# The input x fetched in two halves, and two weight pieces split before the activations

**Profiler page.** The page is one execution under the profiler, slowest core; times in us unless marked ns, Lnnn a source line. Parts: engine busy times, 40 slices in busy tenths (PEclk is TensorE's granted clock), DMA queues, the critical chain, the costliest instruction groups (busy, mean ns, idle before and its releaser), DMA issues.

```text
span 1295.4 us, 20718 instructions
## 1 busy us (share of the span) xinstructions
PE 890.0 (69%) x8789; PEld 605.7 (47%) x8789; DVE 376.9 (29%) x893; ACT 329.6 (25%) x692; POOL 13.3 (1%) x29
## 2 busy tenths in 40 slices
PE   7988986465566566565879779755755656365576
PEld 5977754233334233243669657433423334233345
DVE  5756532010112111111654564310111101110135
ACT  6654341010001001000755654200100110010026
POOL 1000000000000000000000000000000000000000
PEclk9989999797879788798979889997978879887898
DMA  9833689999999999999964335899999999999981
GB/s 352 296 143 130 229 362 428 427 424 429 427 427 424 427 427 427 427 426 403 359 216 163 130 130 208 348 427 427 429 428 429 429 429 429 429 427 427 426 348 49
DMA packets 58187, 457.36 MB, mean 353 GB/s; under 512 B 9321, under 2 KB 11905, under 8 KB 33537
## 3 DMA queue, kind: packets, MB, share of 16 engines
q1 hardware_dynamic: 55344, 453.37, 85.1%
q10 hardware_dynamic: 2768, 2.88, 0.8%
HBM read 455.19 MB, written 1.05 MB: 352 GB/s over the span
## 4 chain that ended last, share of the span: by engine, by line
PE 45%; DMA 41%; DVE 6%; ACT 4%; issue 2%; SPq 0%; DVEq 0%; ACTq 0%
DMA ring<-in_moe_w_up_dram 39%; PE pb L1596 11%; PE pb L1360 8%; PE pb L1340 7%; PE pb L1612 4%; PE pb L1567 4%; PE acc L1379 3%; PE acc L1621 3%; DMA ring<-in_ple_w_gate_dram 2%; DVE work L1142 1%; DVE work L1147 1%; ACT work L773 1%; DVE w_lo L403 1%; DVE hT_lo L924 1%; PE pb L1661 1%
## 5 line engine op out<-in xcount | busy, mean ns | idle before, releaser
L1596 PE MATMUL pb<-ring,work 128*32 128x256 f32 x3968 | 292.4, 459 | 245.5 <-DMA ring<-in_moe_w_up_dram 244.6
L1596 PEld LDWEIGHTS pb<-ring,work 128*32 128x32 f32 x3968 | 160.2, 131 | 371.9 <-issue 328.9
L1612 PE MATMUL pb<-ring,work 128*32 128x256 f32 x2048 | 123.8, 382 | 77.0 <-DVE work L1147 75.6
L1142 DVE TENSOR_TENSOR work<-work,pb 128x128 f32<-128x128 f32 x64 | 23.7, 371 | 514.2 <-ACT work L773 514.2
L773 ACT ACTIVATE work<-pb 128x128 f32<-128x128 f32 x64 | 17.7, 277 | 489.8 <-PE pb L1596 489.8
L403 DVE TENSOR_TENSOR w_lo<-ring,w_hi 128x512 fp32r<-128x512 f32 x176 | 114.8, 691 | 66.7 <-ACT w_hi L394 66.5
L1612 PEld LDWEIGHTS pb<-ring,work 128*32 128x32 f32 x2048 | 64.9, 109 | 135.8 <-DVE work L1147 78.2
L394 ACT ACTIVATE w_hi<-ring 128x512 fp32r<-128x512 f32 x176 | 104.4, 631 | 90.8 <-PE pb L1340 41.1
L778 ACT ACTIVATE work<-pb 32x256 f32<-32x256 f32 x128 | 47.7, 373 | 184.6 <-PE pb L1612 183.1
L1151 DVE COPY work<-pb 32x256 f32<-32x256 f32 x128 | 54.3, 424 | 136.0 <-PE pb L1612 135.2
L1621 PE MATMUL acc<-work 128*128 128x512 f32 x128 | 58.7, 601 | 17.3 <-DVE work L1151 17.3
(11 more groups left out here) (229 smaller groups left out, 916.3 us busy)
## 6 DMA issues: line engine op xcount, KB each, us to landing
ring<-in_moe_w_down_dram SPq DMA_DIRECT2D x64, 2048.0 KB, 28.4
ring<-in_moe_w_gate_dram SPq DMA_DIRECT2D x62, 2048.0 KB, 32.4
ring<-in_moe_w_up_dram SPq DMA_DIRECT2D x62, 2048.0 KB, 34.4
ring<-in_a_w_in_dram SPq DMA_DIRECT2D x7, 2048.0 KB, 16.9
ring<-in_ple_w_gate_dram SPq DMA_DIRECT2D x4, 2048.0 KB, 17.3
ring<-in_w_kv_dram SPq DMA_DIRECT2D x4, 2048.0 KB, 25.8
ring<-in_a_w_o_dram SPq DMA_DIRECT2D x2, 2048.0 KB, 18.8
parked<-in_moe_w_gate_dram SPq DMA_DIRECT2D x2, 2048.0 KB, 13.3
```

The source lines that it names most:

```text
L1142: dve.tensor_tensor(hid.rearrange("p (c a) -> p a c", c=COLS), silu.rearrange("p (a c) -> p a c", c=COLS), pb[:, 2, P:2 * P].rearrange("p ...
L1596: last = pe.matmul(pb[SLOTS * g:SLOTS * g + SLOTS, 2, 0:256], xg[:, c, at:at + SLOTS], both[:, :, cut:cut + P], start=c == 0, stop=c == NC ...
L1612: last = pe.matmul(pb[SLOTS * g:SLOTS * g + SLOTS, 3, 0:256], hidT[:, SLOTS * c:SLOTS * c + SLOTS], ring[:, s_down, cut:cut + 256], start= ...
```

**Timings so far.**

| | before |
|---|---|
| median of 3 runs | 1298.13 us |
| lowest and highest run | 1297.55 and 1302.13 us |
| the profiled execution: its time | 1297.17 us |
| the profiled execution: span of the core | 1295.4 us |
| TensorE busy, share of the span | 890.0 us, 69% |
| VectorE busy | 376.9 us, 29% |
| ScalarE busy | 329.6 us, 25% |
| chain that ended last: TensorE, DMA | 45%, 41% |
| one w_hi piece on ScalarE, one w_lo piece on VectorE, mean | 0.631 and 0.691 us |
| issue to landing of the two 1 MB halves of block 0, median | 6.1 us |
| issue to landing of x (1 MB) | 5.0 us |

**Computes.**

```python
def rmsnorm(x, g):
    xf = x.astype(jnp.float32)
    y = xf * lax.rsqrt(jnp.mean(xf * xf, axis=-1, keepdims=True) + EPS)
    return (y * g.astype(jnp.float32)).astype(x.dtype)

def hgrn2_mixer(h, lb, w_in, out_norm):
    proj = h @ w_in
    q, f_logit, i_val, og = jnp.split(proj, 4, axis=-1)
    ...

def reference(x, ...):
    ...
        h = rmsnorm(x, norm_mix[i])
        if i < N_A_LAYERS:
            mix = hgrn2_mixer(h, lower_bounds[i], a_w_in[i], a_out_norm[i]) @ a_w_o[i]
    ...
        x = x + mix
        x = x + hier_moe(rmsnorm(x, norm_ffn[i]), ...)
```

**Modification.** x is fetched by two DMAs, one for each tile of 128 tokens, each with a semaphore of its own; ScalarE squares each tile and TensorE injects each tile behind its own wait. The first two pieces of weight block 0 are split before the activations: on ScalarE between the root and turned_high, on VectorE between the norm and turned_low. The other six pieces stay where they were.

```diff
-            sp.dma_start(xs[:], x[0].rearrange("(t p) d -> p t d", p=P)).then_inc(x_in, 16)
+            for t in range(NT):
+                sp.dma_start(xs[:, t], x[0].rearrange("(t p) d -> p t d", p=P)[:, t]).then_inc(x_in[t], 16)
...
-            act.wait_ge(x_in, 16)
-            squares(xs, hn[:].rearrange("p t c q -> p t (c q)"))
+            for t in range(NT):
+                act.wait_ge(x_in[t], 16)
+                act.activation(hn[:].rearrange("p t c q -> p t (c q)")[:, t], xs[:, t], ACT.Square,
+                               accum_out=ssq[:, t:t + 1]).then_inc(sq_done, 1)
             roots(0)
+            high(act, ("a", 0), (0, 1))
...
             act.wait_ge(small_in, 16 * 6)
             turned_high(0)
 
-            high(act, ("a", 0), range(PIECES))
+            high(act, ("a", 0), range(2, PIECES))
...
             norm(0, xs)
+            low(dve, ("a", 0), (0, 1))
             dve.wait_ge(small_in, 16 * 6)
             turned_low(0)
-            low(dve, ("a", 0))
+            low(dve, ("a", 0), range(2, PIECES))
...
-            pe.wait_ge(x_in, 16)
+            pe.wait_ge(x_in[0], 16)
             inject(tiles=(0,))
             transposes_by_feature(0)
+            pe.wait_ge(x_in[1], 16)
             inject(tiles=(1,)).then_inc(injected, 1)
```

More of the change, by code:

```diff
@@ L245, in build @@
         pb = ctx.enter_context(nc.psum_tensor("pb", [P, 4, BANK], F32))
-        x_in, small_in, route_in, late_in = sem("x_in"), sem("small_in"), sem("route_in"), sem("late_in")
+        x_in = [sem(f"x_in{t}") for t in range(NT)]
+        small_in, route_in, late_in = sem("small_in"), sem("route_in"), sem("late_in")
         p_in = sem("p_in")
```

**Effect.** Run time stayed within half a per cent, down by 0.24%.

| | before | after |
|---|---|---|
| median of 22 runs | 1298.24 us | 1295.16 us |
| lowest and highest run | 1294.4 and 1302.48 us | 1290.7 and 1298.83 us |
| the profiled execution: its time | 1297.17 us | 1293.02 us |
| the profiled execution: span of the core | 1295.4 us | 1291.3 us |
| TensorE busy | 890.0 us | 887.6 us |

The ratio after to before is 0.9976, with a 95% interval of 0.9967 to 0.9986: 3.1 us less, between 1.8 and 4.3 us (each share of 1298.24). That is within half a per cent, and the forecast of 1296.8 us with its range of 1293.8 to 1300.2 us holds it; the gain is about twice the 1.4 us of the sum.

The account below looks back on a forecast made before the run. The prediction took a chain of waits in the first 17 us to bound the start: 1.9 us won less 0.5 us for the extra issue gives 1.4 us, so 1296.8 us, range 1293.8 to 1300.2 us.

Parts of the forecast that it names:

- the 1.4 us of the sum: Start of the kernel: 1.9 us won by the earlier projection, less 0.5 us for the extra issue, 1.4 us earlier.
- The kernel is bound at its start by a chain of waits: First 17 us: waits bind, not an engine; projection starts at 17.32 us, released by w_lo made after all eight hT_lo.
- The two pieces fit in the idle time of ScalarE and VectorE: Before hT_lo and hT_hi: about 1.4 us on VectorE in 2.23 us idle, 1.3 us on ScalarE in 3.71 us.
- the 10.8 us of the estimate: Weight fetch at the start: the first half lands near 10.8 us, both copies end near 12 us, before hT_hi can start.
- The 6.1 us from issue to landing: First weight half: issued at about 4.7 us, it takes about 6.1 us to land.
- the way to the other side: Weight half lands after 12.9 us, ScalarE waits ahead of hT_hi, start moves back 1 to 2 us; about 1299.8 us.
- The projection then starts at 15.4 to 15.5 us: First projection: needs four hT_lo and the second tile's injection, ending at 15.4 us; starts 1.9 us earlier than 17.3.
- The extra issue of 0.46 us: DMA issue ahead of the small loads: a second issue for x pushes all behind it by 0.5 us.
- its 3.45 us from issue to landing: Last small load, in the chain: 3.45 us long, it releases the first transpose.
- The 15.0 us for hT_lo: Ahead of the first projection: the four of eight hT_lo it needs are there at 15.0 us.
- The gain reaches the end: Expert stage: runs at the DMA's rate, fetches start once dense pieces are split, so the 1.4 us should reach the end.

**Why the time came out as it did.**

The change makes the kernel 3.1 us faster (1.8 to 4.3 us; 1295.16 against 1298.24 us), and the main cause is that TensorE begins the first projection about 2.7 us earlier: at 14.72 and 14.27 us in two traces of the kernel after, at 17.32 and 17.12 us in two of the kernel before. Most of this, 2.25 us, is the wait for w_lo: in the four traces in which hT_lo set the start, the projection began 1.71 to 1.72 us after the first part of hT_lo did, which in the two traces of before would have been 15.07 and 14.87 us. Another 0.3 us is that the last small load, and with it the first transpose, came sooner (7.05 and 6.92 us against 7.27 and 7.33), and the last 0.15 us is that TensorE reached its full pace sooner in the traces of the kernel after, at a moment that differs between executions of one kernel. What follows moves with the start. With the two weight pieces split early but x in one DMA, the start was 15.26 us and the kernel 3.8 us faster (1.6 to 5.8), so in the measured times nothing can be put down to the halves of x; their 0.3 us shows in the traces alone. With x in halves but the pieces in their old place, the start was 16.62 us and no gain could be measured (ratio 0.9995 to 1.0029). With the pieces early and x in four DMAs, the start was 15.23 us and the gain of 1.4 us not clear of noise (ratio 0.9974 to 1.0004). With the whole change and the split of the activations held back by 2.9 us on ScalarE by six dead copies, the start was 17.59 us and the time that of before (ratio 0.999 to 1.0029).

The prediction had 1.4 us, and a time of 1296.8 us. Its range, 1293.8 to 1300.2 us, is twice as wide as the gain, so that the time fell inside it says little of the sum. Step by step:

- *The kernel is bound at its start by a chain of waits, and the w_lo piece behind all eight hT_lo ends it.* Right: with this wait removed, that is with the pieces split early and x in one DMA, the start came 2.06 us earlier than in the first trace of before.
- *The two pieces fit in the idle time of ScalarE and VectorE.* Right: 1.18 and 0.89 us of idle time are left behind them. The weight half was there sooner than the 10.8 us of the estimate: ScalarE took it up at 9.72 us, 5.1 us after its issue at 4.58. The 6.1 us from issue to landing had been the median over the two halves of the block, which in the kernel before took 5.0 and 7.3 us. So the way to the other side, a half that lands later than 12.9 us and holds up hT_hi, was far off.
- *The projection then starts at 15.4 to 15.5 us: four parts of hT_lo are there at 15.0 us, and the injection of the second tile, which ends at 15.4, comes last.* This step missed in what comes last, and by 0.3 to 0.4 us in size. In both traces of the kernel after, the weight load of the projection sat idle for 0.58 and 0.57 us and was released by hT_lo; the projection started 0.25 us ahead of the modelled end of the injection, which is the end that the step had used. The 15.0 us for hT_lo, which it had set aside, was the term to go by. Only in the trace with the pieces split early and x in one DMA, where the transposes took 3.00 us, did the injection come last.
- *The extra issue of 0.46 us pushes the small loads, and with them the start, back by 0.5 us.* This is the step that failed, by its sign. The last small load was issued 0.39 us later (4.08 against 3.69), but the sum kept its 3.45 us from issue to landing, and these fell to 2.84 us. With x in one DMA the first transpose, which needs this load, started at 7.27, 7.33 and 7.19 us in three traces; with x in two, at 7.05, 6.92, 6.57 and 6.65 us. The means are 7.26 and 6.80, so the issue that should have cost 0.5 us won 0.5 us, and 0.3 us in the kernel after itself. The term was mis-sized by 0.8 to 1.0 us, most of the difference between 1.4 and 2.7 us; the 0.3 to 0.4 us of the step above is nearly all the rest. What the issue did push is the weights: ScalarE could take up the first half at 9.20 us with x in one DMA and at 9.72 us in the kernel after, which was off the path. With x in four DMAs the load was issued another 0.94 us later and flew 2.73 us, and the first transpose fell back to 7.89 us, so more issues do not go on winning. Why the load flew less behind two DMAs isn't shown. In all eight traces it landed behind x, 1.3 us after ScalarE had taken up the last of x where x came in one DMA and 0.8 to 1.0 us where it came in two, so a wait in the queue fits; but ScalarE took up the last of x at 5.86 and 5.87 us in the kernel before and at 6.05 and 5.81 us in the kernel after, so it isn't that x was out of the way sooner.
- *The gain reaches the end, as the experts run at the rate of the DMA.* Right in the medians, which differ by 3.1 us where the starts differ by 2.7. The profiled pair can't show it: its lead was 4.17 us at the first gather of the experts and 4.1 us at the end of the span, but in eight traces the way from there to the end took 1119.6 to 1122.7 us, so that the two agree is partly luck.

The profiled pair overstates the change: 4.1 us of span, where the medians differ by 3.1. Of the 4.17 us at the first gather, 2.6 are the start and 1.6 a stretch of 3 us in which TensorE ran at 1.2 instead of 2.4 GHz in the one execution and not in the other. Four traces of kernels with a late first projection (16.6 us or later) had three such extra stretches and four with an early one had three as well, at other places, though both of the changed kernel itself had none. So it isn't shown that the change prevents it. What bears on it: at 18 to 21 us the stretch was seen in two of three traces in which TensorE had been idle for 1.95 us or more just before the first projection, and in none of the five in which it had been idle for 1.40 us or not at all; the change takes this idle time away. The medians leave 0.4 us, with an uncertainty of over 1 us, for such an effect. It stays open.

Among the rules of the Trainium skill, the page "DMA: Bandwidth & Descriptors", section "Queues, rings and completion order", says that a DMA engine's descriptors are consumed in ring order and that a semaphore increment lands only after every earlier write of that engine. The traces agree: in all eight the last small load, issued behind x, landed 0.8 to 1.3 us after ScalarE had taken up the last of x.

**What to carry to other kernels.**

When a small load is on the path at the start of a kernel, don't take its time from issue to landing over from another arrangement of what is ahead of it in the queue: here it fell from about 3.4 us to between 2.4 and 2.8 us when the DMA ahead was cut in two, more than the 0.4 us of the further issue, and with four there was nothing more to win. Where an engine does independent work behind a wait in its program order (here the split of a weight that had been in for some 6 us), moving it ahead of the wait costs nothing as long as the idle time holds it, and what it saves is the distance to the next operation that can end the wait, read as a time on the engine that waits: here from 17.32 us to the 15.07 us at which hT_lo would have released it. For TensorE read it off the weight load, as the end of a matmul is modelled. With a gain of 0.2%, compare the trace's milestones one by one and not its span, since a clock stretch of 1.5 us falls in one execution and not in the next, and the last 1120 us alone scattered by 3 us.

**What was not expected of the hardware.**

With x in two DMAs bytes move sooner, but x is complete no sooner. The windows of the kernel before, and then of the kernel after, have DMA share and GB/s in their last two columns:

```profile
...
2.00:2.50 0.50, 0.00 (x0) 0.00 (x0) 0.00 (x0) 0.26 (x2) 0.50 (x3) 1.00 0.10 8
2.50:3.00 0.50, 0.00 (x0) 0.00 (x0) 0.00 (x0) 0.02 (x1) 0.50 (x6) 1.00 0.76 287
```

```profile
...
2.00:2.50 0.50, 0.00 (x0) 0.00 (x0) 0.00 (x0) 0.26 (x2) 0.50 (x3) 1.00 1.14 213
2.50:3.00 0.50, 0.00 (x0) 0.00 (x0) 0.00 (x0) 0.02 (x1) 0.50 (x6) 1.00 0.78 205
```

Both first DMAs are issued at 0.80 us, the second half of x at 1.25 us. From 2.0 to 2.5 us the queue moves 8, 49 and 82 GB/s in the three traces with x in one DMA, and 188 to 262 GB/s in the four with x in two. But ScalarE takes up x, and then the second half of x, at about the same time in the kernel before and after:

```profile
...
5.86 1.06 ACT L579 ACTIVATE hn<-xs 128x1024 f32<-128x1024 f32 x1 [3.33 <-DMA xs<-in_x_dram]
```

```profile
...
6.05 1.06 ACT L635 ACTIVATE hn<-xs 128x1024 f32<-128x1024 f32 x1 [0.23 <-DMA xs<-in_x_dram]
```

The runs don't show why.

TensorE's first work runs at half its later pace while the granted clock in the records reads 1.00, as in this window of the kernel before:

```profile
...
7.00:18.00 11.00, 8.78 (x31) 4.96 (x32) 7.78 (x19) 6.85 (x18) 0.00 (x0) 1.00 1.05 392
```

The four matmuls that inject the first tile took 3.78 us, the same four of the second tile 1.88 us. The pace changed at a moment that differed between executions, during the transposes or just before them: in two of the kernel before the 16 transposes took 2.48 and 2.16 us, in two of the kernel after 2.28 and 1.97 us, with the pieces alone 3.00 us. From the first transpose to the projection the kernel after took 7.67 us in one trace and 7.35 in the other, for no reason that lies in the kernel, and with the pieces alone 8.07 us. The page "TensorE: Matmul & The Clock Gate" of the Trainium skill, in "Part 1: The HAM clock gate", says that the number of slow matmuls at a kernel's start varies from run to run of the same kernel; these traces agree in the durations, while their granted clock column does not show it.

The stretches at 1.2 GHz wander too: the unchanged kernel had its extra one at 67 to 70 us in one execution and at 18 to 21 us in the other, at the same price of about 1.5 us.
